# A transformer block's key projections, stick-breaking attention and latent attention in one block instead of three, on eight cores

## The chip, the cores and the metric

The kernel runs on the 8 cores of one Trainium2 chip, all with the same program and their own share of the queries. The metric is the device time in microseconds (us) of the slowest core.

## The reference, cut to what matters

One layer of an encoder: 2048 tokens, width 1024, float32. After a layer norm with modulation, one input projection gives queries, keys and values for 8 stick-breaking heads of width 64, and latents from which queries, keys and values of 8 latent heads come. Both attentions are causal.

```python
proj = h @ w_in[l]
sb_q, sb_k, sb_v, c_q, c_kv, k_rope = jnp.split(proj, split_at, axis=-1)
...
# stick-breaking, for each block of 128 queries:
z = einsum('bqhd,bkhd->bhqk', q_blk, k_pre) * (SB_HEAD_DIM ** -0.5)
log_keep = where(strict, log_sigmoid(-z), 0.0)
log_later = cumsum(log_keep, axis=3, reverse=True) - log_keep
w = where(strict, exp(log_sigmoid(z) + log_later), 0.0)
y = einsum('bhqk,bkhd->bqhd', w, v_pre)
...
# latent attention:
scores = (einsum(qn_blk, kn_pre) + einsum(qr_blk, kr_pre)) * (MLA_QK_DIM ** -0.5)
p = softmax(where(allowed, scores, finfo.min)); y = einsum(p, v_pre)
...
mix = concatenate([sb_y, mla_y]) @ w_o[l]
x = layer_norm(ALPHA * x + (1 + gate1) * mix)
x = layer_norm(ALPHA * x + (1 + gate2) * (square(relu(h2 @ w_up)) @ w_down))
```

## The kernel before

Each core projects keys and values of all tokens for itself and keeps them in its own scratch in HBM; queries (256 tokens per core, every eighth token), attention, output projection and MLP are made for its own tokens. Every product is made of high and low parts (`products`: three matmuls), so each result that leaves PSUM is copied by ScalarE (the high part), and VectorE or GpSimd subtracts it from the full value (the low part). Each engine runs a program written by hand that waits on semaphores; all loads and stores are issued by SyncE, in one order, on one queue.

The stages, each a `Scope` with its own `Block`, so that at its end all engines meet in a barrier, and then the scope's semaphores are cleared and all engines meet again:

1. `phase_begin`: modulation, own queries (stored in scratch), first group of 512 tokens.
2. `phase_keys`: four groups of 512 tokens. A group is 20 jobs: 4 latents (LAT), 4 stick-breaking key jobs (SBK), 4 stick-breaking value jobs (SBV, 24 matmuls each) and 8 short jobs for latent keys and values (LATE, 6 matmuls each). Jobs take turns in 5 PSUM banks; a bank is free when its low part is made (`job_low`). In the last group `order` mixes the last two SBV jobs among the LATE ones. Value tiles leave through two slots (`vals`): ScalarE's copy (L806) waits for the store that had the slot (`vals_stored`). The last stores are followed by loads of queries into `hq`, which held the low parts of the activations. Keys of stick-breaking heads 0 and 1 are loaded in the last group, once the group's SBK stores have landed; heads 2 and 3 only after the barrier, since their place `kv` is allocated then.
3. `phase_stick_breaking`: 40 units in a pipeline, a unit being one head's scores for 512 keys. A step issues the scores of unit k on TensorE (three PSUM banks `ps_z`), ScalarE's sigmoid (k-1), VectorE's scan with a multiply (k-2, L1213), GpSimd's difference that gives the weights (k-3), TensorE's transposes (k-4), the split by ScalarE and VectorE (k-5) and the product with the values (k-6). Five units make a head. `KEY_RING` holds keys of 4 heads (1 MB each), `VALUE_RING` values of 2 pairs of heads (2 MB each); SyncE loads the next when the last unit that uses a place is done. The stage ends with a wait for latent queries (`mq`, `mq_r`), `krot` and the first output weights (`down_raw`).
4. `phase_latent_attention`: scores of a head in 5 banks, minimum, exponential, transposes, values, with three heads in flight.
5. `phase_finish`: output projection, norm, MLP, norm.

Of the kernel before, what the change touches and what calls it, by code (L numbers as in the profile page):

```python
# [22 lines left out]
P = 128  # L23
# [45 lines left out]
class Scope:  # L69


    def __init__(self, nc, phase):
        self.nc, self.phase, self.ctx, self.sems = nc, phase, ExitStack(), []

# [15 lines left out]
    def sem(self, name):  # L90
        self.sems.append(self.nc.alloc_semaphore(f"{self.phase}_{name}"))
        return self.sems[-1]

    def block(self):
        return self.ctx.enter_context(self.nc.Block())
# [436 lines left out]

def head_keys(R, L, h):

    r = h % KEY_RING
    return R["wk"][r][:, 0:SEQ] if r < 2 else L["kv"][:, r - 2, :]


def load_head_keys(eng, W, R, L, h):

    eng.dma_start(head_keys(R, L, h).bitcast(F32), W["k"][h]).then_inc(R["k_loaded"][h % KEY_RING], 16)
# [9 lines left out]
def load_queries(eng, W, R, heads):  # L551

    for half in range(2):
        eng.dma_start(R["hq"][half * HD:(half + 1) * HD, heads, :].bitcast(F32), W["q"][heads].rearrange("h p t -> p h t")).then_inc(R["q_loaded"], 16)


def phase_keys(nc, T, W, R, A):
# [12 lines left out]
    with Scope(nc, "k") as s:  # L570
# [113 lines left out]
        def _(sp):  # L684
# [38 lines left out]
            for g in range(NG):  # L723
# [17 lines left out]
                if g == NG - 1:  # L741
# [320 lines left out]
def phase_stick_breaking(nc, T, W, R, L, F):  # L1062
# [5 lines left out]
    WARM_FIRST, WARM_STEP = 8, 2  # L1068
# [13 lines left out]
    with Scope(nc, "s") as s:  # L1082
# [22 lines left out]
        wo_loaded = s.sem("wo_loaded")  # L1105
# [16 lines left out]
        def _(sp):  # L1122

            def load_keys(h):
                if h >= KEY_RING:
                    sp.wait_ge(z_done, LAST_OF[h - KEY_RING] + 1)
                load_head_keys(sp, W, R, L, h)
# [5 lines left out]

# [911 lines left out]
```

## Time and profile before

| | |
|---|---|
| time, median of 2 runs | 861.65 us (858.66 to 864.63) |
| the profiled execution | 867.1 us; span of its slowest core (7) 865.4 us |
| spans of cores 0 to 7 | 852.5, 856.6, 855.3, 859.5, 851.3, 856.5, 857.3, 865.4 us |
| busy share | TensorE 84%, VectorE 58%, ScalarE 41%, GpSimd 29% |
| DMA | 169.61 MB, mean 196 GB/s over the span |

The stages on core 7: projections until 392, stick-breaking until 511, latent attention until 608, final stage until the end. In the profile's lines PE is TensorE's matmuls, PEld its weight loads, DVE VectorE, ACT ScalarE, POOL GpSimd, SP SyncE, and a q behind an engine's name is its sequencer. L805 is line 805 of the kernel. The text in square brackets is the idle time of the engine just before the instruction, with what ended it. All times are from the start of the span on core 7.

### The profile page before, as it was taken

Reading aid. Unit: us, or ns where it says so; the run is one execution under the profiler, and the core shown is the slowest. Engines: PE = TensorE matmul, PEld = TensorE weight load, DVE = VectorE, ACT = ScalarE, POOL = GpSimd, SP = SyncE. Lnnn points to the kernel's source line nnn. Section 1 sums busy time; section 2 is a strip of 40 time slices with the busy share of each in tenths; the row PEclk is TensorE's granted clock in tenths of the full one; section 3 lists DMA queues with packets and bytes.
Section 4 is the critical chain, followed back from the end, with each engine's and each line's share of the span. In section 5 each row is a group of like instructions: output and inputs, shape, how many; then the busy total and the mean of one; then the engine's idle time right before and its main releaser. Section 6 shows DMA issues by size and latency. Waiting matters only on the chain. (4 is left out here: it accounts for less than half of the span.)

```text
span 865.4 us, 13021 instructions; the slowest of 8 cores (851.3 to 865.4 us)
## 1 busy us (share of the span) xinstructions
PE 726.1 (84%) x4010; PEld 617.1 (71%) x4010; DVE 501.9 (58%) x771; ACT 355.6 (41%) x591; POOL 254.9 (29%) x193
## 2 busy tenths in 40 slices
PE   0857999899989999993885868998856989999992
PEld 0535887788778878872774757887745978999991
DVE  4574497747756773532897766775475272333326
ACT  3105533512331251231584536665533445555540
POOL 0004352401130140010553422354056682444420
PEclk9978999999999999996998899998886999999997
DMA  8995647878794681889969858530483544556401
GB/s 249 331 324 164 195 156 226 270 190 183 229 264 161 199 271 45 240 280 221 324 205 254 284 169 305 195 98 1 131 299 115 178 156 148 193 195 191 151 1 48
DMA packets 79154, 169.61 MB, mean 196 GB/s; under 512 B 4176, under 2 KB 44016, under 8 KB 75888
## 3 DMA queue, kind: packets, MB, share of 16 engines
q1 hardware_dynamic: 79088, 168.79, 63.3%
q8 instruction: 34, 0.56, 0.3%
q14 instruction: 32, 0.26, 0.1%
HBM read 129.71 MB, written 39.06 MB: 195 GB/s over the span
## 5 line engine op out<-in xcount | busy, mean ns | idle before, releaser
L1759 POOL TENSOR_TENSOR f_up_l<-f_up_raw,f_up_h 128x2048 fp32r<-128x2048 f32 x16 | 74.8, 4676 | 113.7 <-ACT f_up_h L1713 113.7
L1828 DVE TENSOR_TENSOR f_a_l<-f_act,f_a_h 128x256 fp32r<-128x256 f32 x32 | 30.2, 945 | 83.5 <-ACT f_a_h L1747 83.5
L105 PE MATMUL f_ps_u<-r_wk,f_up_h 128*128 128x256 f32 x256 | 72.9, 285 | 0.1
L106 PE MATMUL f_ps_u<-r_wk,f_up_l 128*128 128x256 f32 x256 | 72.8, 284 | 0.0
L107 PE MATMUL f_ps_u<-r_wk,f_up_h 128*128 128x256 f32 x256 | 72.8, 284 | 0.0
L1790 DVE TENSOR_TENSOR f_down_l<-r_down_raw,f_down_h 128x2048 fp32r<-128x2048 f32 x18 | 44.6, 2477 | 41.3 <-ACT f_down_h L1718 41.3
L105 PE MATMUL f_ps_d<-f_down_h,f_a_h 128*128 128x512 f32 x128 | 51.4, 401 | 4.8 <-DVE f_a_l L1828 4.8
L1718 ACT ACTIVATE f_down_h<-r_down_raw 128x2048 fp32r<-128x2048 f32 x20 | 38.3, 1913 | 33.8 <-PE f_ps_d L107 24.9
L106 PE MATMUL f_ps_d<-f_down_h,f_a_l 128*128 128x512 f32 x128 | 51.1, 399 | 0.0
L105 PE MATMUL a_ps<-a_h_h,a_wk_h 128*128 128x512 f32 x128 | 49.9, 390 | 1.4 <-PEq L82 1.4
L105 PEld LDWEIGHTS f_ps_u<-r_wk,f_up_h 128*128 128x128 f32 x256 | 49.7, 194 | 1.6 <-issue 0.5
L107 PE MATMUL f_ps_d<-f_down_l,f_a_h 128*128 128x512 f32 x128 | 50.7, 396 | 0.0
L105 PE MATMUL a_ps<-k_wv_h,a_h_h 128*128 128x512 f32 x128 | 50.4, 394 | 0.0
L850 POOL TENSOR_TENSOR r_hq<-a_h_f,a_h_h 128x512 fp32r<-128x512 f32 x24 | 30.5, 1283 | 67.2 <-ACT a_h_h L781 67.2
L106 PEld LDWEIGHTS f_ps_u<-r_wk,f_up_l 128*128 128x128 f32 x256 | 49.4, 193 | 1.1
L107 PE MATMUL a_ps<-k_wv_l,a_h_h 128*128 128x512 f32 x128 | 49.9, 390 | 0.0
L106 PE MATMUL a_ps<-k_wv_h,r_hq 128*128 128x512 f32 x128 | 49.9, 390 | 0.0
L107 PE MATMUL a_ps<-r_hq,a_wk_h 128*128 128x512 f32 x128 | 49.9, 389 | 0.0
L106 PE MATMUL a_ps<-a_h_h,a_wk_l 128*128 128x512 f32 x128 | 49.8, 389 | 0.0
L107 PEld LDWEIGHTS f_ps_u<-r_wk,f_up_h 128*128 128x128 f32 x256 | 49.4, 193 | 0.0
L850 POOL TENSOR_TENSOR k_lat_l<-a_h_f,k_lat_h 128x512 fp32r<-128x512 f32 x8 | 10.1, 1287 | 127.7 <-ACT k_lat_h L781 127.7
L799 ACT ACTIVATE k_keys<-a_ps 64x512 fp32r<-64x512 f32 x28 | 16.6, 592 | 75.7 <-PE a_ps L107 62.0
(308 smaller groups left out, 2034.4 us busy)
## 6 DMA issues: line engine op xcount, KB each, us to landing
a_raw<-ada_later SPq DMA_DIRECT2D x32, 512.0 KB, 5.2
v_scratch<-k_vals SPq DMA_DIRECT2D x32, 512.0 KB, 4.6
l_vpair<-v_scratch SPq DMA_DIRECT2D x8, 2048.0 KB, 11.8
f_up_raw<-w_up SPq DMA_DIRECT2D x16, 1024.0 KB, 5.6
r_down_raw<-w_down SPq DMA_DIRECT2D x16, 1024.0 KB, 5.8
k_scratch<-k_keys SPq DMA_DIRECT2D x28, 512.0 KB, 4.8
b_ada<-ada_first SPq DMA_DIRECT2D x8, 1024.0 KB, 16.4
a_x<-x SPq DMA_DIRECT2D x16, 512.0 KB, 9.2
```

What stands on the lines that cost most here:

```text
L105: pe.matmul(out, wh, xh, start=first, stop=False)
L106: pe.matmul(out, wl, xh, start=False, stop=False)
L107: return pe.matmul(out, wh, xl, start=False, stop=last)
L799: nc.scalar.activation(to[0:HD, 0, :], ps[0:HD, bank(g, j), :], ACT.Copy)
L850: nc.gpsimd.tensor_tensor(low_of(g, k), h_f[:, read(g, k) % F_RING, :], high_of(g, k).bitcast(F32), ALU.subtract).then_inc(turn_low, 1)
L1718: nc.scalar.activation(down_h[:, i % SLOTS, :, :], down_raw[:, i % SLOTS, :, :], ACT.Copy).then_inc(down_high, 1)
L1759: nc.gpsimd.tensor_tensor(up_l[:, i % SLOTS, :, :], up_raw[:, i % SLOTS, :, :], up_h[:, i % SLOTS, :, :].bitcast(F32), ALU.subtract).then_ ...
L1790: nc.vector.tensor_tensor(down_l[:, i % SLOTS, :, :], down_raw[:, i % SLOTS, :, :], down_h[:, i % SLOTS, :, :].bitcast(F32), ALU.subtract) ...
L1828: nc.vector.tensor_tensor(a_l[:, f % 3, :], act2[:, f % 2, :], a_h[:, f % 3, :].bitcast(F32), ALU.subtract).then_inc(al_made, 1)
```

## The change

- Stages 2, 3 and 4 share one `Block`: `Scope` takes an outer scope, which owns the semaphores, and a shared block. The barriers and clearings between these stages are gone; each stage returns a table of its semaphores (`K`, `S`), and each engine of the next one waits on those that it needs.
- PSUM: stick-breaking's three score banks lie where jobs had banks, so scores of unit n < 3 wait for `job_low`; the latent stage's banks are dealt so that each lies on one of stick-breaking's, with a wait of its own.
- `kv` is now allocated from the start and holds the low key weights `wk_l` first; keys of four heads are loaded in the last group of stage 2. In the final stage `up_h` lies there.
- The order of the last group's jobs: the fourth SBV job comes ahead of the last four LATE jobs. Queries of heads 0 and 1 are loaded behind its store, with a semaphore of their own (`first_q_loaded`).
- In stage 3 SyncE's order is: values 0 (once the stores that it reads have landed), queries of heads 2 to 7, values 1, tables, keys 4 and 5, values 2, `krot`, `mq_r`, keys 6 and 7, `mq`, values 3, latent keys 0 and 1, values 4, output weights.
- GpSimd makes `zeros` one step later, since its place held value tiles; mask columns stand in for zeros in the warming matmuls and in the scan's second operand, which the scan's bypass ignores. The first eight warming matmuls are gone.

```diff
@@ phase_keys
             if g < NG - 1:
                 return list(range(JOBS))
-            return list(range(SBV + 2)) + [LATE, LATE + 1, LATE + 2, LATE + 3, SBV + 2, LATE + 4, LATE + 5, SBV + 3, LATE + 6, LATE + 7]
+            return list(range(SBV + 2)) + [LATE, LATE + 1, SBV + 2, LATE + 2, LATE + 3, SBV + 3] + list(range(LATE + 4, JOBS))
...
-                    for h in range(2):
-                        load_head_keys(sp, W, R, None, h)
+                    for h in range(KEY_RING):
+                        load_head_keys(sp, W, R, h)
...
-                    if g == NG - 1 and j == LATE + 6:
-                        sp.wait_ge(job_done, seq(g, SBV + 3) + 1)
-                        load_queries(sp, W, R, slice(0, 2))
+                    if g == NG - 1 and j == LATE + 4:
+                        load_queries(sp, W, R, slice(0, 2), R["first_q_loaded"])
...
-            load_queries(sp, W, R, slice(2, HEADS))
-            for i in range(2):
-                sp.wait_ge(keys_stored[i], 16 * NG * 4)
-                sp.wait_ge(vals_stored[i], 16 * NG * 4)
-            sp.wait_ge(rot_stored, 16 * NG)
@@ phase_stick_breaking, SyncE
+            for i in range(2):
+                sp.wait_ge(K["vals_stored"][i], K["first_values"][i])
             load_values(0)
-            load_keys(2)
-            load_keys(3)
+            load_queries(sp, W, R, slice(2, HEADS), R["q_loaded"])
+            sp.wait_ge(K["job_done"], K["jobs"])
             load_values(1)
+            for i in range(2):
+                sp.wait_ge(K["keys_stored"][i], K["stores"])
...
+            sp.wait_ge(K["rot_stored"], K["rot_stores"])
             sp.dma_start(L["krot"]...)
...
+            load_keys(6)
+            load_keys(7)
             for half in range(2):
                 sp.dma_start(L["mq"]...)
-            load_keys(6)
-            load_keys(7)
+            load_values(3)
             for i in range(2):
-                sp.dma_start(F["down_raw"]...)
-            load_values(3)
+                sp.wait_ge(K["vals_stored"][i], K["stores"])
             load_keys(HEADS)
             load_keys(HEADS + 1)
             load_values(4)
-            sp.wait_ge(l_loaded, 16 * 6)
-            sp.wait_ge(wo_loaded, 16 * 2)
+            for i in range(2):
+                sp.dma_start(F["down_raw"]...)
@@ ScalarE
+                if k == HIGH:
+                    for i in range(2):
+                        act.wait_ge(K["vals_stored"][i], K["stores"])
@@ VectorE
+            dve.wait_ge(K["job_done"], K["jobs"])
@@ GpSimd
-            nc.gpsimd.memset(zeros[:, :].bitcast(F32), 0.0).then_inc(zeros_made, 1)
+            pool.wait_ge(K["job_done"], K["jobs"])
...
+                if k == MUL + 1:
+                    for i in range(2):
+                        pool.wait_ge(K["vals_stored"][i], K["stores"])
+                    nc.gpsimd.memset(zeros[:, :].bitcast(F32), 0.0).then_inc(zeros_made, 1)
@@ TensorE
+                if n < Z_BANKS:
+                    pe.wait_ge(K["job_low"], K["jobs"] - 4 + n)
...
+                if n == 0:
+                    pe.wait_ge(K["job_low"], K["jobs"])
+                    pe.wait_ge(K["turn_read"], K["turns"])
...
-            pe.wait_ge(zeros_made, 1)
-            warm(WARM_FIRST)
-            pe.wait_ge(R["q_loaded"], 32)
+            pe.wait_ge(R["first_q_loaded"], 32)
@@ phase_latent_attention, SyncE
-            load_keys(2)
-            load_keys(3)
+            for h in (2, 3):
+                sp.wait_ge(S["z_done"], S["heads_scored"][HEADS - 4 + h])
+                load_keys(h)
+            sp.wait_ge(S["pv_done"], S["units"])
             load_values(1)
@@ TensorE (the other engines wait in the same way)
+                    if k == 0:
+                        pe.wait_ge(S["left_made"], S["units"])
+                        pe.wait_ge(S["l_loaded"], 16 * 6)
+                        pe.wait_ge(S["tables_made"], HEADS)
@@ build_program
+        R["kv"] = r.sb("kv", [P, 2, SEQ], F32R)
+            A["wk_l"] = R["kv"][:, :, :].rearrange("p a (k n) -> p (a k) n", n=SBW)
+            begun = ExitStack()
+            shared = begun.enter_context(nc.Block())
+            K = phase_keys(nc, T, W, R, A, r, shared)
...
+            S = phase_stick_breaking(nc, T, W, R, L, F, K, r, shared)
+            phase_latent_attention(nc, T, W, R, L, F, S, r, shared)
+            begun.close()
```

## Rows read from the trace of the kernel before

**Rows 1.** TensorE's timeline at joint 1: start, duration, line, operation
```profile
391.90 0.39 PE L107 MATMUL a_ps<-k_wu_l,k_lat_h 128*128 128x512 f32 x1
406.79 2.47 PE L1310 MATMUL s_ps_y<-s_zeros 128*128 128x256 f32 x10 [14.50 <-POOL s_zeros L1228]
409.06 1.05 PE L1262 MATMUL s_ps_z<-r_wk,r_hq 128*128 128x512 f32 x2
...
421.98 0.47 PE L1293 MATMUL s_ps_y<-s_zeros 128*128 128x512 f32 x1
```

**Rows 2.** ScalarE's timeline ahead of and behind joint 1
```profile
378.83 0.60 ACT L806 ACTIVATE k_vals<-a_ps 128x512 fp32r<-128x512 f32 x1 [5.61 <-DMA v_scratch<-k_vals]
...
385.00 0.60 ACT L806 ACTIVATE k_vals<-a_ps 128x512 fp32r<-128x512 f32 x1 [3.87 <-DMA v_scratch<-k_vals]
...
394.20 0.60 ACT L806 ACTIVATE k_vals<-a_ps 128x512 fp32r<-128x512 f32 x1 [1.37 <-DMA v_scratch<-k_vals]
...
412.19 1.56 ACT L1167 ACTIVATE s_ps_z<-s_ps_z 128x512 f32<-128x512 f32 x3
```

**Rows 3.** SyncE's timeline: when loads and stores were issued
```profile
366.26 0.80 SPq L541 DMA_DIRECT2D r_wk<-k_scratch  x2
369.42 1.38 SPq L712 DMA_DIRECT2D v_scratch<-k_vals  x2
...
395.69 0.33 SPq L712 DMA_DIRECT2D v_scratch<-k_vals  x1
...
406.11 0.38 SPq L548 DMA_DIRECT2D l_vpair<-v_scratch  x1
```

**Rows 4.** DMAs issued at 369.4, 395.7, 393.0, 406.1, 396.1: KB each, us to landing
```profile
v_scratch<-k_vals SPq DMA_DIRECT2D x2, 512.0 KB, 9.4
...
v_scratch<-k_vals SPq DMA_DIRECT2D x1, 512.0 KB, 9.0
...
r_hq<-q_scratch SPq DMA_DIRECT2D x2, 256.0 KB, 5.1
...
l_vpair<-v_scratch SPq DMA_DIRECT2D x1, 2048.0 KB, 11.8
...
r_hq<-q_scratch SPq DMA_DIRECT2D x2, 768.0 KB, 13.7
```

**Rows 5.** TensorE's timeline inside stick-breaking, where it stood idle
```profile
446.43 0.70 PE L1262 MATMUL s_ps_z<-r_wk,r_hq 128*128 128x512 f32 x2 [1.67 <-DVE s_left_a L1213]
...
456.67 0.70 PE L1262 MATMUL s_ps_z<-r_wk,r_hq 128*128 128x512 f32 x2 [1.33 <-DVE s_left_a L1213]
...
473.85 1.19 PE L1262 MATMUL s_ps_z<-l_kv,r_hq 128*128 128x512 f32 x2 [8.27 <-DMA l_kv<-k_scratch]
...
490.83 0.47 PE L1293 MATMUL s_ps_y<-s_zeros 128*128 128x512 f32 x1 [1.63 <-DMA l_vpair<-v_scratch]
```

**Rows 6.** TensorE's timeline at joint 2
```profile
511.57 0.47 PE L1538 MATMUL m_ps_s<-r_wk,l_mq 128*128 128x512 f32 x1 [3.04 <-PEq L82]
```

**Rows 7.** Stretches: length, each engine's busy time, granted clock, DMA share, GB/s
```profile
368.00:380.00 12.00, 11.06 (x51) 8.86 (x50) 3.56 (x6) 5.52 (x10) 1.99 (x2) 1.00 0.93 302
442.10:473.80 31.70, 20.48 (x140) 17.64 (x138) 27.14 (x33) 19.35 (x37) 15.46 (x19) 0.91 0.97 236
474.00:491.00 17.00, 14.43 (x81) 11.96 (x82) 12.21 (x15) 8.23 (x15) 6.81 (x8) 0.87 1.00 334
...
392.00:435.00 43.00, 25.59 (x146) 21.57 (x144) 23.46 (x37) 16.12 (x29) 13.44 (x18) 0.80 1.04 283
...
512.60:515.60 3.00, 3.00 (x8) 2.35 (x8) 0.44 (x1) 0.00 (x0) 0.00 (x0) 0.50 0.74 232
```

**Rows 8.** Timeline at joint 3: GpSimd's last operation and TensorE's first
```profile
606.90 0.72 POOL L1465 TENSOR_TENSOR r_y<-m_y_all,m_shares 64x256 f32<-64x256 f32 x1 [0.20 <-POOL m_y_all L1461]
...
608.94 3.75 PE L1849 MATMUL f_ps_t<-r_ident,r_mod 128*128 128x128 f32 x16 [4.71 <-PEq L82]
```

**Rows 9.** GpSimd's timeline: weights of the second and third unit
```profile
416.63 2.09 POOL L1244 TENSOR_TENSOR s_w<-s_left_a 128x512 f32<-128x512 f32 x2
```

More of the change, by code:

```diff
@@ L548, in load_pair_values, with load_queries, phase_keys @@
     eng.dma_start(L["vpair"][:, pair % VALUE_RING, :, :].bitcast(F32), source).then_inc(R["v_loaded"][pair % VALUE_RING], 16)
-def load_queries(eng, W, R, heads):
+def load_queries(eng, W, R, heads, loaded):
     for half in range(2):
-        eng.dma_start(R["hq"][half * HD:(half + 1) * HD, heads, :].bitcast(F32), W["q"][heads].rearrange("h p t -> p h t")).then_inc(R["q_loaded"], 16)
-def phase_keys(nc, T, W, R, A):
+        eng.dma_start(R["hq"][half * HD:(half + 1) * HD, heads, :].bitcast(F32), W["q"][heads].rearrange("h p t -> p h t")).then_inc(loaded, 16)
+def phase_keys(nc, T, W, R, A, r, shared):
     BANKS = 5
@@ L569, in phase_keys @@
     F_RING = A["h_f"].shape[1]
-    with Scope(nc, "k") as s:
+    with Scope(nc, "k", r, shared) as s:
         x = A["x"]
@@ L1059, in _, with phase_stick_breaking @@
                     mm.then_inc(job_done, 1)
-def phase_stick_breaking(nc, T, W, R, L, F):
+        last_value = value_slot(NG - 1, SBV + 3)
+        return {
+            "job_done": job_done, "job_low": job_low, "jobs": NG * JOBS, "turn_read": turn_read, "turns": NG * TURNS,
+            "keys_stored": keys_stored, "vals_stored": vals_stored, "rot_stored": rot_stored, "stores": 16 * NG * 4, "rot_stores": 16 * NG,
+            "first_values": [16 * sum(v % 2 == i for v in range(last_value + 1)) for i in range(2)],
+        }
+def phase_stick_breaking(nc, T, W, R, L, F, K, r, shared):
     KEEP, SCAN, MUL, TURN, HIGH, LOW, VALUES, Y_LOW = 1, 2, 3, 4, 5, 5, 6, 7
@@ L1081, in phase_stick_breaking @@
     HALF = P // 2
-    with Scope(nc, "s") as s:
+    with Scope(nc, "s", r, shared) as s:
         sq = R["hq"]
@@ L1335, in phase_latent_attention @@
     HALF = P // 2
-    with Scope(nc, "m") as s:
+    with Scope(nc, "m", r, shared) as s:
         vpair = L["vpair"]
@@ L1536, in product @@
                 keys = slice(j * TG, (j + 1) * TG)
-                key = head_keys(R, L, h)[:, keys]
+                key = head_keys(R, h)[:, keys]
                 pe.matmul(out, mq[:, h, at:at + width], key, start=True, stop=False, skip_group_check=True)
@@ L1545, in turn @@
                 for b in range(4):
-                    mm = pe.transpose(ps_t[:, u % 2, b, :], weights(h, u)[:, b * P:(b + 1) * P], R["ident"][:, :])
+                    mm = pe.transpose(ps_t[u % 2][:, b, :], weights(h, u)[:, b * P:(b + 1) * P], R["ident"][:, :])
                 mm.then_inc(turned, 1)
             def slot_free(h, u):
+                if h == 0 and u == A0:
+                    pe.wait_ge(S["low_made"], S["units"])
                 if u >= 2:
@@ L1560, in values @@
                 pe.wait_ge(low_made, n + 1)
+                if h == 0 and u == A0:
+                    pe.wait_ge(S["y_sum_made"], HEADS)
                 if u == A0:
@@ L1604, in _ @@
                     at_least(pe, b_exp, k)
-                    product(ps_s[:, B, :], k, 0, P, 0, True).then_inc(b_done, 1)
+                    if k == 0:
+                        pe.wait_ge(S["low_made"], S["units"] - 2)
+                    product(ps_b[:, :], k, 0, P, 0, True).then_inc(b_done, 1)
                 if made(k - 1):
```

98 lines of the change are left out of this document (56 added, 42 removed).

## The prediction, made before the change was run

> **What bounds the kernel now.** I read the page first: TensorE is busy 84% of the span, so only stretches in which it stands still, or runs at half clock, can be worth anything; the page's chain of waits covers the last stage only, which the change leaves alone but for one buffer. I therefore followed TensorE's timeline over the three joints that the change touches, then asked of each engine and of SyncE's queue what ended last there. All times are of core 7, the slowest.
> Joint 1, key projections to stick-breaking: the last projection matmul starts at 391.90, the next one at 406.79, the first score at 409.06 and the first value step at 421.98 [rows 1]. So TensorE is idle for 14.5 us and the pipeline behind it needs another 12.9 us to fill. ScalarE's last copy of the stage is at 394.20 and its first sigmoid at 412.19 [rows 2]. SyncE issues the last store at 395.69 and the first load of the next stage at 406.11 [rows 3]; that store took 9.0 us to land [rows 4], so 404.7, and 1.4 us of clearing and barrier follow. What ends last at this joint is thus a store's landing and the joining of all engines on it, no compute.
> Inside stick-breaking a step (one unit of 512 keys) takes (456.67 - 446.43)/5 = 2.05 us, and VectorE's scan and subtraction fill it. Two waits break this: 8.27 us on a key load before the scores at 473.85, and 1.63 us on a value load before 490.83 [rows 5]. There the DMA queue is the bound.
> Joint 2, to the latent attention, leaves TensorE idle for 3.04 us [rows 6], and it then runs for 3.0 us at granted clock 0.50, 1.2 GHz [rows 7]. Joint 3, to the final stage: GpSimd's last operation ends at 606.90 + 0.72 = 607.62, TensorE starts at 608.94 [rows 8].
>
> **The change part by part.** The profiled execution took 867.1 us (865.4 of span and 1.7 around it), 5.4 more than the median of 861.65; the terms below are differences, so they are taken off either.
>
> *The joints' barriers go, the stores' waits stay, but each stands on one engine.* GpSimd now waits for every value store before it makes zeros and the second unit's weights; ScalarE waits for the same ahead of its step 5 (the fifth sigmoid and the first split are behind that); SyncE's first value load waits only for the stores it reads. TensorE's first scores wait for two heads of queries, and for the banks that the last jobs leave. The order of the last twelve jobs is changed so that the last product that reads the activations comes four small jobs before the end, which lets those queries load early.
>
> *Keys of four heads, not two, are loaded at 366.26, and that has a price.* The value stores follow on the same queue. The first two value stores were issued at 369.42 [rows 3] and landed 9.4 us later [rows 4]; ScalarE needs the first one's slot and stood still until 378.83 [rows 2]. Two more heads are 2.1 MB; from 368 to 380 the queue moved 302 GB/s at a busy share of 0.93 [rows 7], so those stores land 6.9 us later, at 385.8. The row shows the store landing behind the loads.
> By the Trainium skill, "DMA: Bandwidth & Descriptors", section "Queues, rings and completion order", each DMA engine takes descriptors in ring order although completions are not ordered by issuing engine; by the first half the whole 6.9 us is paid, by the second a part may be overtaken, which is the first rival below.
> From there the two value slots set the pace. One turn of a slot (copy, subtraction, store, landing) is 385.00 - 378.83 = 6.2 us [rows 2], of which some 4.5 is the landing. Values 3, 5, 7 of the stage are then at 385.8, 392.0, 398.2, and the last, value 8, 1.7 us on, at 399.9, against 394.20 before. TensorE would be held too (a bank is freed only by the subtraction), by 2 to 3 us, but that stays under the values' chain. The first queries are issued behind value 6's store, at about 395.7, and take 5.1 us as before [rows 4]: 400.8. ScalarE is free at 400.5. So the first score comes at 400.8 for 409.06: a gain of 8.3 us, and the fill runs as before if nothing in it is later.
> Three things could be. The second unit's weights at 416.63 [rows 9] would be due at 408.3; the last store goes at 401.6 and lands by 406.1 at 4.5 us, by 410.6 at the 9.0 of rows 4: cost 0 to 2.3, I take 0, as the queries of the other six heads no longer share the queue with it. The first value load goes at 402.0 and takes 11.8 us [rows 4]: 413.8, due at 421.98 - 8.3 = 413.7: just in time. The other six heads of queries (1.6 MB) are behind it, 5.2 to 6.7 us at 302 to 236 GB/s, so at about 420, and are due three steps after the first value step, at most 6.1 us on, 419.8; steps of the fill can be shorter. I take 1.0 us lost, bounds 0 and 4.
> Joint 1: +8.3 - 1.0 = 7.3 us (bounds 3 to 15, the latter with no price for the keys).
>
> *Order of loads inside stick-breaking.* The keys of heads 6 and 7 now come ahead of the latent queries (2.1 MB), and the output projection's first weights (2.1 MB) go behind the last value load. At 236 GB/s (442.1 to 473.8 [rows 7]) the key load lands 8.9 us earlier, 464.9 for 473.8; TensorE stood ready at 473.85 - 8.27 = 465.6, so that wait goes. Late next is the value load of heads 6 and 7. It landed at 490.8; 2.1 MB fewer ahead of it at 334 GB/s [rows 7] is 6.3 us: 484.5. Without any wait it would be used at: the scores of head 6 one head's five steps after 456.67, 466.9, and six steps more, 479.2. So 5.3 of the 11.6 us lost now remain and 6.3 are gained (bounds 0, if the queue moves its bytes no sooner than now, and 11.6, if neither wait is left). SyncE also waits for head 7's keys to be free ahead of the latent queries, but those are not used before the latent stage.
>
> *Joint 2* has no barrier: +3.0 us. Banks that the last steps of stick-breaking still hold are asked for one by one, and those steps are done when their turn comes. The 3.0 us at half clock did 1.5 us of work; TensorE is thinly used before the joint either way, so I take half: +0.8. Together 3.8 (bounds 2.5 and 4.5). The output weights (6.3 us of the queue) now lie ahead of the keys of latent head 2, which the third head of that stage uses; the work of two heads hides them.
>
> *Joint 3* keeps the block's barrier and loses the clearing of semaphores and one barrier, out of 1.3 us: +0.4 (0 to 1.0). The clearing moves to the program's end, at most 0.5 us there, in the same bounds. Mask columns in place of zeros for the warming matmuls and as the scan's unused operand: same shapes, nothing. The first eight warming matmuls go, inside the idle stretch, nothing.
>
> Sum: 7.3 + 6.3 + 3.8 + 0.4 = 17.8 us. 861.65 - 17.8 = 843.9, so 844 (849.3 against the profiled 867.1). Two per cent of the median is 17.2 us: the line is at 844.4, almost on the forecast, and about this is what a measurement of this kernel can tell from no change.
>
> **The rivals.**
> *Stores are not held up by the key loads* (chance 0.17): the 6.9 us is not paid, or the queue has room (its busy share was 0.93 there, not 1). The first score then follows the last job closely, joint 1 gains 7.3 + 6.9 = 14.2, total 24.7: 837. For it: in mid-stage a slot's turn leaves only 4.5 us for a landing. Against: the first value stores needed 9.4 us just behind two heads of keys.
> *Stick-breaking stays bound by its queue* (0.20): bytes moved forward meet a queue that is full from 392 to 435 (busy share 1.04 [rows 7]), values for heads 6 and 7 arrive no sooner after their order is given, the 6.3 us are not gained: 11.5 in all, 850.
> *The landing of stores becomes the bound, and it ends slower* (0.05): two slots, two turns from 385.8 and a last landing on which GpSimd and ScalarE wait, with loads always in the same queue. Each us by which a landing exceeds 4.5 costs three. The gain is used up at 4.5 + 17.8/3 = 10.4 us; at 13.7, the slowest landing at this joint (queries) [rows 4], the loss is 9.8: 871. For it: stores at the joint took up to 9.0. Against: in mid-stage they took the 4.5 of a slot's turn.
> By the Trainium skill, "Perfetto Trace Analysis", section "DMA Instruction — HWDGE (DVE, Sync)", the semaphore's own write waits for the data's and can be surprisingly late when the target is HBM; no row here parts the two.
> *The joint does not open* (0.04): waits spread over five engines come to the same moment as the barrier, first score near 405; gain some 8, 854.
>
> **How the numbers follow.** My forecast, a gain of 13 to 22 us (840 to 849), has 0.52; the rest, 0.02, is what I have not thought of. The likeliest time is 844. From 835 to 853 lie the forecast, the second rival and most of the first: 0.86 less the first's tail, about 8 in 10. Faster by over 2%: the forecast's better part 0.30, the first rival 0.17, others 0.02, so 0.49. Within 2%: the rest of the forecast, the second and fourth rival and the near part of the third, 0.48. Slower by over 2%: 0.03.
>
> **What would show it.** In the profile after: the first value copy that waits for a store at 385 to 387 rather than 378.8 (right), at 379 (first rival); first score 8 us earlier relative to the projections, with ScalarE's last value copy just ahead; a TensorE wait on key or value loads that remains once, at head 6's values, of about 5 us, and none before head 6's scores; no gap between the last value product and the first latent score. The number would be wrong if the slowest core is another one than that which was late in the projections, or if the wait for head 2's queries is far over 4 us.

## The result, and the profile after

The changed kernel takes 855.7 us (median of 11 runs, 851.09 to 896.84) where the kernel before took 867.53 beside it (10 runs, 858.66 to 924.86): a ratio of 0.9889, 95% interval 0.9845 to 0.9932. That is 9.6 us of gain (13.4 to 5.9), not 17.8. The profiled execution took 850.76 us, its slowest core, now core 5, 849.2.

I compared stretches of all eight cores, since a single core's can mislead. In the table each number is the mean of eight cores of one profiled execution, worked out from TensorE's timelines. "First score" runs from the last projection's end to the first score, "fill" from there to the first value step, "stick-breaking" from there to the last value product; the sum is of these three. Some cores of a few of these executions show a lower granted clock, which lengthens their projections or their final stage; neither is in the table, nor is what does not bear on an experiment.

```
                               first score  fill  stick-br.   sum   joint 2  latent  joint 3
before                            15.0      12.5     83.3    110.8     3.0     92.6     4.7
changed                            7.2      15.8     81.9    104.9    -0.1     92.1     3.7
E0 changed, again                  6.2      16.5     83.0    105.7    -0.1     91.8     3.7
E1 old order of loads              6.5      16.7     87.1    110.3
E2 two heads of keys early         2.0      15.8     93.1    110.9
E3 last key stores later           6.2      12.4     87.4    106.0
E4 queries in two loads            7.7      16.0     80.0    103.7
E5 latent queries last             7.9      16.1     78.1    102.1
E6 queue dealt by need             7.0      13.1     74.8     94.9    -0.1     92.3     3.7
E7 warming matmuls in the wait     7.5      16.3     82.6    106.4
E8 second joint alone             14.9      12.2     83.7    110.8    -0.2     92.2     3.7
E9 before, two loads by need      15.3      12.9     74.4    102.6     3.0     94.3     4.7
E10 E6 again                       7.2      13.2     74.9     95.3    -0.1     92.0     3.7
E11 E8 and E9 together            16.2      12.3     74.5    103.0    -0.2     91.9     3.7
```

TensorE of the changed kernel, core 5, over joint 1 (answers to [rows 1]; in brackets the idle time before and what ended it):

```profile
387.89 0.40 PE L109 MATMUL a_ps<-k_wu_l,k_lat_h 128*128 128x512 f32 x1
396.74 0.77 PE L1333 MATMUL s_ps_y<-r_mask 128*128 128x256 f32 x2 [8.45 <-DMA r_hq<-q_scratch]
397.31 1.05 PE L1280 MATMUL s_ps_z<-r_wk,r_hq 128*128 128x512 f32 x2
...
413.50 0.77 PE L1316 MATMUL s_ps_y<-s_zeros 128*128 128x512 f32 x1 [4.05 <-DMA l_vpair<-v_scratch]
...
421.00 0.69 PE L1280 MATMUL s_ps_z<-r_kv,r_hq 128*128 128x512 f32 x2 [0.36 <-DMA r_hq<-q_scratch]
```

The first score comes 9.0 us behind the last projection for 16.8 on core 7 before. What TensorE waits for here is no longer the barrier but the queries of heads 0 and 1 (8.45 us, 4.9 to 8.5 on the eight cores). And two waits are new: 4.05 us for the first load of values and 0.36 for the queries of head 2. On the eight cores these are 2.1 to 4.0 us (mean 3.0) and 0.4 to 3.0 (mean 1.7).

ScalarE there (answers to [rows 2]):

```profile
379.20 0.60 ACT L802 ACTIVATE k_vals<-a_ps 128x512 fp32r<-128x512 f32 x1 [10.81 <-DMA v_scratch<-k_vals]
...
385.12 0.60 ACT L802 ACTIVATE k_vals<-a_ps 128x512 fp32r<-128x512 f32 x1 [2.80 <-DMA v_scratch<-k_vals]
...
393.80 0.60 ACT L802 ACTIVATE k_vals<-a_ps 128x512 fp32r<-128x512 f32 x1 [1.58 <-DMA v_scratch<-k_vals]
...
401.02 1.07 ACT L1179 ACTIVATE s_ps_z<-s_ps_z 128x512 f32<-128x512 f32 x2
```

SyncE's issues on core 5 (answers to [rows 3]; the second column is how long the issue itself took):

```profile
362.24 0.80 SPq L543 DMA_DIRECT2D r_wk<-k_scratch  x2
363.08 1.38 SPq L543 DMA_DIRECT2D r_kv<-k_scratch  x2
364.58 1.83 SPq L714 DMA_DIRECT2D v_scratch<-k_vals  x2
...
390.09 1.30 SPq L556 DMA_DIRECT2D r_hq<-q_scratch  x2
391.50 0.52 SPq L707 DMA_DIRECT2D k_scratch<-a_wk_h  x1
392.22 0.33 SPq L714 DMA_DIRECT2D v_scratch<-k_vals  x1
393.79 0.37 SPq L707 DMA_DIRECT2D k_scratch<-a_wk_h  x1
395.28 0.32 SPq L714 DMA_DIRECT2D v_scratch<-k_vals  x1
396.07 0.57 SPq L550 DMA_DIRECT2D l_vpair<-v_scratch  x1
396.70 9.27 SPq L556 DMA_DIRECT2D r_hq<-q_scratch  x2
406.08 0.95 SPq L550 DMA_DIRECT2D l_vpair<-v_scratch  x1
```

And the landings of what was issued from 362 to 369 and from 396 to 397 (answers to [rows 4]; KB each, us from issue to landing):

```profile
r_kv<-k_scratch SPq DMA_DIRECT2D x2, 1024.0 KB, 12.3
v_scratch<-k_vals SPq DMA_DIRECT2D x2, 512.0 KB, 14.5
...
l_vpair<-v_scratch SPq DMA_DIRECT2D x1, 2048.0 KB, 17.2
r_hq<-q_scratch SPq DMA_DIRECT2D x1, 768.0 KB, 19.7
```

The first value load took 17.2 us, for 11.8 in [rows 4]: four stores of 512 KB were issued in the 4.6 us ahead of it. In the mean of the eight cores it took 15.4 us, for 11.4 before; on all eight, four stores were still in flight when it was issued, and before none. The issue of the queries behind it held SyncE for 9.27 us.

Farther on, TensorE on core 5 (answers to [rows 5, 6, 8]): one wait for the queue is left in stick-breaking, at the values of heads 6 and 7, none at the keys of head 6; the next line is joint 2 (no bracket, no idle time), the last one joint 3.

```profile
478.73 0.77 PE L1316 MATMUL s_ps_y<-s_zeros 128*128 128x512 f32 x1 [3.67 <-DMA l_vpair<-v_scratch]
...
497.28 0.47 PE L1572 MATMUL m_ps_a<-r_wk,l_mq 128*128 128x512 f32 x1
...
593.99 3.65 PE L1896 MATMUL f_ps_t<-r_ident,r_mod 128*128 128x128 f32 x16 [3.75 <-PEq L2024]
```

Stretches of core 5 (columns as in [rows 7]): the queue while the first value stores wait, TensorE's clock at joint 2, and behind the new wait for values.

```profile
366.00:378.00 12.00, 12.00 (x54) 9.90 (x53) 2.07 (x4) 2.38 (x4) 0.00 (x0) 1.00 1.00 369
...
497.40:500.40 3.00, 3.00 (x14) 2.33 (x15) 1.86 (x7) 0.60 (x1) 0.00 (x0) 1.00 0.99 351
413.50:417.50 4.00, 4.00 (x16) 3.60 (x17) 0.00 (x0) 0.58 (x1) 0.30 (x1) 0.50 1.07 200
```

At joint 2 the granted clock stays at 1.00, 2.4 GHz. Behind the 4.05 us wait it is 0.50, 1.2 GHz, and 16 matmuls fill 4 us.

### The profile page after: what moved, and what is told of

It is laid out like the page before. It is cut to its first block and busy times, and to the rows that moved or that the text cites. A ratio compares the mean times of both kernels' runs of the same rounds, so it can differ in the third digit from the quotient of the medians.

```text
span 849.2 us, 12952 instructions; the slowest of 8 cores (837.2 to 849.2 us)
## 1 busy us (share of the span) xinstructions
PE 726.6 (86%) x4002; PEld 616.7 (73%) x4002; DVE 500.1 (59%) x771; ACT 355.7 (42%) x591; POOL 255.3 (30%) x193
## 5 line engine op out<-in xcount | busy, mean ns | idle before, releaser
L1806 POOL TENSOR_TENSOR f_up_l<-f_up_raw,r_kv 128x2048 fp32r<-128x2048 f32 x16 | 74.9, 4680 | 110.8 <-ACT r_kv L1760 110.8
L107 PE MATMUL f_ps_u<-r_wk,r_kv 128*128 128x256 f32 x256 | 73.3, 286 | 0.1
L109 PE MATMUL f_ps_u<-r_wk,r_kv 128*128 128x256 f32 x256 | 73.2, 286 | 0.0
L107 PEld LDWEIGHTS f_ps_u<-r_wk,r_kv 128*128 128x128 f32 x256 | 49.9, 195 | 1.6 <-issue 0.5
L108 PE MATMUL a_ps<-a_h_h,r_kv 128*128 128x512 f32 x128 | 49.8, 389 | 0.0
L109 PEld LDWEIGHTS f_ps_u<-r_wk,r_kv 128*128 128x128 f32 x256 | 49.8, 195 | 0.0
L846 POOL TENSOR_TENSOR k_lat_l<-a_h_f,k_lat_h 128x512 fp32r<-128x512 f32 x8 | 10.2, 1294 | 128.0 <-ACT k_lat_h L777 128.0
## 6 DMA issues: line engine op xcount, KB each, us to landing
l_vpair<-v_scratch SPq DMA_DIRECT2D x8, 2048.0 KB, 14.2
```

Of the source, the lines that this page charges most:

```text
L107: pe.matmul(out, wh, xh, start=first, stop=False)
L108: pe.matmul(out, wl, xh, start=False, stop=False)
L109: return pe.matmul(out, wh, xl, start=False, stop=last)
L846: nc.gpsimd.tensor_tensor(low_of(g, k), h_f[:, read(g, k) % F_RING, :], high_of(g, k).bitcast(F32), ALU.subtract).then_inc(turn_low, 1)
L1806: nc.gpsimd.tensor_tensor(up_l[:, i % SLOTS, :, :], up_raw[:, i % SLOTS, :, :], up_h[:, i % SLOTS, :, :].bitcast(F32), ALU.subtract).then_ ...
```

## The experiments

**E0, the changed kernel again.** Of the 13.2 us between the mean spans (856.8 and 843.6), 2.8 lie in the projections ahead of the change's joints.

> The changed kernel once more, unaltered, for a second trace and a closer ratio. Read as the mean of eight cores, the first trace has 7.2 us from the last projection to the first score, 15.8 from there to the first value step, 81.9 to the last value product, 104.9 in all (before: 15.0, 12.5, 83.3, 110.8). Theory Q (SyncE's queue is the bound from the end of the projections until head 2 of stick-breaking; an opened joint turns into waits on the first value load and on queries): these four numbers come again within 1 us each, ratio to before 0.985 to 0.993. Rival N (the 2.8 us that the projections themselves were shorter is part of the gain and comes from the new job order): projections again end 2 to 4 us earlier than before's on this chip, ratio nearer 0.985.

Measured: 861.51 us, ratio 0.9881 (0.9838 to 0.9923). The last projection ends at 392.7, where it was 387.3 in the first profile and 390.1 before: those 2.8 us belong to no part of the change. Over the fourteen profiles of the table the last projection ends at 387.3 to 394.2 with the new order of jobs and at 390.1 to 395.5 with the old. The sum came again within 0.8 us.

**E1, the old order of loads in the middle of stick-breaking.**

```diff
-            load_keys(6)
-            load_keys(7)
             (latent queries mq)
+            load_keys(6)
+            load_keys(7)
+            (first output weights)
             load_values(3)
```

> The changed kernel with the loads inside stick-breaking in the old order: latent queries ahead of the keys of heads 6 and 7, output weights ahead of the values of heads 6 and 7. If the new order earns what I forecast, the stretch from first value step to last value product grows by 6 us (81.9 to 88), and a wait of 6 to 8 us on keys stands again before the scores of head 6. By theory Q as the traces now have it, the new order earned some 4.7 and the rest of the stretch was lost elsewhere: 81.9 to between 85 and 87.5. If the order earns nothing because the queue moves its bytes no sooner: within 1 us of 81.9.

Measured: 867.11 us, ratio 0.9931 (0.9874 to 0.9988); the sum is 4.6 us above E0's. The wait for the keys of head 6 is back, at 6.2 to 10.2 us; on core 2:

```profile
474.30 1.19 PE L1280 MATMUL s_ps_z<-r_kv,r_hq 128*128 128x512 f32 x2 [8.49 <-DMA r_kv<-k_scratch]
```

So the order earns 4 to 5 us. And what is left without it, 110.3, is hardly better than the 110.8 of before: *with the old order of loads, opening joint 1 earns 0.5 us,* which is less than the 0.8 between the two profiles of the changed kernel.

**E2, keys of two heads early, as before.**

```diff
-                    for h in range(KEY_RING):
+                    for h in range(2):
                         load_head_keys(sp, W, R, h)
...
             load_values(0)
+            load_keys(2)
+            load_keys(3)
             load_queries(sp, W, R, slice(2, HEADS), R["q_loaded"])
```

> The changed kernel with the keys of heads 2 and 3 loaded behind the first values, ahead of the queries of heads 2 to 7, instead of beside those of heads 0 and 1 in the last projection group. Rival K (the early keys are the cost): value stores are no longer held up, the last store goes 4 to 5 us earlier, the first score 2 to 4 us earlier, first values land 4 us earlier, and the sum from last projection to last value product falls by 4 us from 104.9. Theory Q: the same bytes have to pass the same queue before head 2's scores; the first value step comes 3 to 4 us earlier, but the wait for head 2's queries grows from 1.7 to 6 us or more, and the sum stays within 2 us of 104.9 or rises.

Measured: 865.62 us, ratio 0.9968 (0.9925 to 1.0011). The key loads do hold up the stores: without two heads of them the first score comes 4.2 us earlier than in E0 (2.0 for 6.2), and the first value store behind the loads takes 7.6 us in the mean of eight cores, as in the kernel before (7.8), for 14.2 in the changed one. But the keys are in the queue later, and all of it is given back and more; core 2:

```profile
399.82 0.47 PE L1335 MATMUL s_ps_y<-r_mask 128*128 128x256 f32 x2 [1.55 <-DMA r_hq<-q_scratch]
...
416.02 0.47 PE L1318 MATMUL s_ps_y<-s_zeros 128*128 128x512 f32 x1 [3.39 <-DMA l_vpair<-v_scratch]
431.44 1.19 PE L1282 MATMUL s_ps_z<-r_kv,r_hq 128*128 128x512 f32 x2 [9.71 <-DMA r_hq<-q_scratch]
```

**E3, the last two stores of latent keys behind the first value load.**

```diff
+                    if g == NG - 1 and j in (LATE + 4, LATE + 6):
+                        continue          # stored by the next stage
...
             load_values(0)
+            K["store_last_keys"](sp)
             load_queries(sp, W, R, slice(2, HEADS), R["q_loaded"])
```

> The changed kernel with the last two key stores (1 MB in all, needed only by latent heads) issued behind the first value load instead of ahead of it. Theory Q: every byte taken from in front of the first value load brings it forward: 1 MB at the 250 GB/s of that stretch is 4 us, so it lands 3 to 4 us earlier, the wait of 3.0 us on it nearly goes, the last value store lands earlier too, and the sum falls from 104.9 to 100 to 102. Rival K, or a bound by the fill of the pipeline itself: the first value step moves by less than 1 us and the sum stays within 1 us of 104.9.

Measured: 861.62 us, ratio 0.9895 (0.9815 to 0.9975). The wait for the first values is gone on seven cores (0.9 us on core 4), the load takes 11.8 us in the mean for 15.4, and the fill is back at 12.4 us: 1 MB of stores ahead of that load is what made it late. But the same 1 MB is now ahead of the queries of head 2, and they wait for 4.2 to 8.9 us; core 2:

```profile
393.87 0.77 PE L1340 MATMUL s_ps_y<-r_mask 128*128 128x256 f32 x2 [2.81 <-DMA r_hq<-q_scratch]
...
406.32 0.47 PE L1323 MATMUL s_ps_y<-s_zeros 128*128 128x512 f32 x1
...
417.32 1.19 PE L1287 MATMUL s_ps_z<-r_kv,r_hq 128*128 128x512 f32 x2 [6.88 <-DMA r_hq<-q_scratch]
```

The sum, 106.0, is E0's.

**E4, queries of heads 4 to 7 behind the second value load.**

```diff
-            load_queries(sp, W, R, slice(2, HEADS), R["q_loaded"])
+            load_queries(sp, W, R, slice(2, 4), R["q_loaded"])
...
             load_values(1)
+            load_queries(sp, W, R, slice(4, HEADS), R["late_q_loaded"])
```

> The changed kernel, with the load of the queries of heads 2 to 7 cut in two: heads 2 and 3 stay ahead of the second load of values, heads 4 to 7 go behind it with a semaphore of their own. Theory that the shared queue is what costs (each megabyte ahead of a landing delays it): the wait for queries ahead of the scores of head 2 (0.4 to 3.0 us on the eight cores of the changed kernel, 1.7 in the mean) goes to nothing, nothing else moves, and the time from the last projection to the last value product falls by 1 to 2 us from 105 to 106. Rival, that this wait only stands in for another that comes due at the same place (the first load of values, which landed late): that time stays within 0.5 us.

Measured: 859.92 us, ratio 0.9913 (0.9878 to 0.9948). No core waits for the queries of head 2 any more. The first values are late as before the edit (waits of 1.0 to 4.3 us, the load 15.1 us in the mean for 15.4): what makes them late is not the bytes behind them. The sum is 1.2 to 2.0 us lower than in the two runs of the changed kernel; in the whole time it can't be seen.

Two costs come out from under the wait for queries. From the first value step to that of head 1 it is 7.1 us on the three cores whose clock stays at 1.00 in the four microseconds behind that step, as in the kernel before (7.3), and 8.6 to 9.4 us on the five where it is 0.50 to 0.70: there the slower clock costs 1.6 to 2.3 us. And the mask tables are now behind the moved queries: ScalarE waits for them on every core (1.1 to 5.7 us), and head 2 takes 12.7 us for 10.6.

**E5, the latent queries behind the last values.**

```diff
-            (latent queries mq)
             load_values(3)
+            (latent queries mq)
```

> The changed kernel, with the loads of the latent attention's queries moved behind the last load of values (heads 6 and 7). Theory that the wait that is left at the values of head 6 (0 to 5.4 us on the eight cores, 2.7 in the mean, and 1.2 more in the head behind it) is this queue's order and nothing else: it goes, the stretch of stick-breaking from its first value product to its last falls from 82 or 83 us to about 78.5, and the kernel gains 3 to 4 us. Rival: the key tiles ahead of it are as much to blame and the wait stays at 1 to 3 us, or the latent attention's first scores now wait for their queries: the gain is under 1 us.

Measured: 857.66 us, ratio 0.988 (0.9831 to 0.9929). The wait for the values of heads 6 and 7 is gone on every core, the stretch falls from 82 or 83 us to 78.1 and the latent stage keeps its 92.1. In the whole time this is still inside the interval.

**E6, the queue dealt by need,** E3, E4 and E5 together with two more changes: the last key stores go behind the second value load, not the first, and the mask tables are asked for six steps later.

```diff
             load_values(0)
-            load_queries(sp, W, R, slice(2, HEADS), R["q_loaded"])
+            load_queries(sp, W, R, slice(2, 4), R["q_loaded"])
             sp.wait_ge(K["job_done"], K["jobs"])
             load_values(1)
+            K["store_last_keys"](sp)
+            load_queries(sp, W, R, slice(4, HEADS), R["late_q_loaded"])
+            load_keys(4)
...
+            load_values(3)
             (latent queries mq)
-            load_values(3)
```

> The changed kernel with its queue dealt by when each transfer is needed: first values, queries of heads 2 and 3, second values, then the last two stores of key pairs, then the queries of heads 4 to 7, the keys of head 4, and so on, and the latent attention's queries behind the last values. Theory of the shared queue: the wait for the first values (3.0 us in the mean) goes, as it did with the last key stores later, and so do those for queries and for the values of head 6. From the last projection: first score 6 to 7 us, first value product 12.3 us later, stretch 75.5 to 79 us, 94 to 98 us in sum against 105 to 106, and a ratio to the kernel before of 0.976 to 0.980. Rival, that the bytes are too many in these 35 us whatever their order: one wait takes the place of another (keys of head 4, or values of heads 2 and 3) and the sum stays above 103 us.

Measured: 851.81 us against 869.09, ratio 0.9743 (0.9706 to 0.978). SyncE's issues on core 5:

```profile
392.90 2.83 SPq L714 DMA_DIRECT2D v_scratch<-k_vals  x2
395.88 0.37 SPq L550 DMA_DIRECT2D l_vpair<-v_scratch  x1
396.30 3.47 SPq L556 DMA_DIRECT2D r_hq<-q_scratch  x2
400.18 0.38 SPq L550 DMA_DIRECT2D l_vpair<-v_scratch  x1
400.66 9.82 SPq L1064 DMA_DIRECT2D k_scratch<-a_wk_h  x2
```

Landings of what was issued from 394 to 399, and of the second value load and the moved stores from 399 to 402:

```profile
l_vpair<-v_scratch SPq DMA_DIRECT2D x1, 2048.0 KB, 11.5
v_scratch<-k_vals SPq DMA_DIRECT2D x1, 512.0 KB, 3.9
...
l_vpair<-v_scratch SPq DMA_DIRECT2D x1, 2048.0 KB, 15.4
...
k_scratch<-a_wk_h SPq DMA_DIRECT2D x1, 512.0 KB, 17.2
```

The first value load is issued as early as in the changed kernel (395.88 and 396.07), but takes 11.5 us for 17.2. The store that takes 17.2 us is now one that nobody waits for. On TensorE of core 5 the first value step has no wait ahead of it, and no wait for a DMA is left until the latent stage (on six others 0.3 to 1.9 us for the first values, and on three 2.0 to 2.6 for the keys of head 6):

```profile
407.63 0.47 PE L1326 MATMUL s_ps_y<-s_zeros 128*128 128x512 f32 x1
...
482.39 0.47 PE L1582 MATMUL m_ps_a<-r_wk,l_mq 128*128 128x512 f32 x1
```

The load takes 12.1 us in the mean of eight cores. The sum falls by 10 to 11 us to 94.9. E3, E4 and E5 by their sums are worth 0, 1.2 to 2.0 and 2.8 to 3.6 alone: at the first joint the queue hands each wait to the next in it, until the order is right for all.

**E7, twelve matmuls that compute nothing ahead of the first value step.**

```diff
+                if n == 0:
+                    warm(WARM_AHEAD)      # 12
```

> The changed kernel with 12 matmuls that compute nothing put ahead of the first value step, where TensorE stands 2 to 4 us for the first load of values. Theory that the first head is slow (10.0 to 12.6 us from the first value product to that of head 1, against 7.3 in the kernel before) because the granted clock falls to 0.50 behind that wait: the clock stays at 1.00 there on cores where it fell, and the first head takes 1 to 2 us less. Rival, that the first head is slow because of its transfers (queries of head 2) alone: its time stays as it is, and the kernel is the same or up to 1 us slower.

Measured: 860.23 us, ratio 0.9915 (0.9878 to 0.9952), sum 106.4: no gain; the first head takes 12.6 us in the mean, for 11.0 and 11.2 in the changed kernel. The clock still fell on five of eight cores (in the changed kernel on six, and on all eight in E0). Core 5 and core 3, the four microseconds behind the first value step (granted clock is the third column from the right):

```profile
419.90:423.90 4.00, 4.00 (x21) 3.48 (x20) 0.65 (x2) 1.18 (x2) 1.03 (x1) 0.66 1.07 207
...
423.20:427.20 4.00, 3.82 (x29) 3.33 (x27) 3.12 (x5) 2.09 (x4) 2.37 (x3) 1.00 1.06 215
```

and TensorE at the first value step and at head 2's scores, first core 5, then core 3:

```profile
419.63 0.47 PE L1317 MATMUL s_ps_y<-s_zeros 128*128 128x512 f32 x1 [2.21 <-DMA l_vpair<-v_scratch]
...
427.22 0.71 PE L1281 MATMUL s_ps_z<-r_kv,r_hq 128*128 128x512 f32 x2 [1.88 <-DMA r_hq<-q_scratch]
...
422.90 0.47 PE L1317 MATMUL s_ps_y<-s_zeros 128*128 128x512 f32 x1
...
430.49 0.70 PE L1281 MATMUL s_ps_z<-r_kv,r_hq 128*128 128x512 f32 x2 [3.47 <-DMA r_hq<-q_scratch]
```

On core 3 the clock stayed at 1.00, and TensorE waited 1.6 us longer for the same queries. From the first value step to head 2's scores it is 7.6 us on both. In the changed kernel too the two cores at 1.00 (3 and 6) waited longest, 3.0 and 2.9 us. The slower clock cost nothing there, as the landing decides; in E4, where no such landing was left to wait for, it cost 1.6 to 2.3 us.

**E8, the second joint alone, in the kernel before.** Stick-breaking and the latent stage share a block, nothing else.

```diff
+            shared = begun.enter_context(nc.Block())
+            S = phase_stick_breaking(..., shared)
+            phase_latent_attention(..., S, r, shared)
```

> The kernel before, with stick-breaking and the latent attention in one block and nothing else of the change: the key projections keep their own block, the loads keep their order. Forecast's step for this joint: 3.0 us between the last value product and the first latent score go to nothing (-0.1 in the changed kernel), and 0.5 to 0.8 us come from the granted clock that does not fall over it; the joint ahead of stick-breaking stays at 15.0 + 12.5 us, the wait for the keys of head 6 stays at 6 to 8.5 us, and the ratio to the kernel before is 0.9955 to 0.9965. Rival: the latent attention's first products now wait for something that the barrier hid, and its stretch of 92.6 us grows by as much as is saved; ratio 1.000.

Measured: 867.17 us, ratio 0.9968 (0.992 to 1.0017). The joint goes from 3.0 to -0.2 us, the latent stretch from 92.6 to 92.2, the block's other end from 4.7 to 3.7; nothing else moves. In the whole time it can't be seen, as the interval holds 1.

**E9, the kernel before with its barriers, two groups of loads moved.**

```diff
-            (latent queries mq)
             load_keys(6)
             load_keys(7)
-            (first output weights)
             load_values(3)
+            (latent queries mq)
+            (first output weights)
```

> The kernel before with all its barriers, where only two groups of loads are moved in the middle of stick-breaking: the latent attention's queries and the output weights go behind the load of the last values. Theory that the queue's order there is worth most by itself: the wait ahead of the scores of head 6 (6.1 to 8.5 us on all eight cores) goes and so do 1 to 3 us in the heads behind it, the stretch from the first value product to the last falls from 83.3 to 75 to 77 us, everything else stays, and the ratio is 0.990 to 0.993, as good as the whole change. Rival: the transfers moved are then late themselves at the latent attention, whose first score waits for its queries (joint of 3.0 us grows by 3 us or more), or the barrier does: the ratio is 0.996 or above.

Measured: 863.08 us against 870.29, ratio 0.9939 (0.9889 to 0.999). On no core is there a wait for a DMA in stick-breaking, and the stretch is 74.4 us: 8.9 less than before, nearly twice what the change got from its own order. But 1.7 us come back in the latent stage. Core 0 of E9 at joint 2, TensorE's timeline and then the first 6 us of the latent stage:

```profile
495.04 0.77 PE L1538 MATMUL m_ps_s<-r_wk,l_mq 128*128 128x512 f32 x1 [3.04 <-PEq L82]
```

```profile
495.00:498.00 3.00, 2.96 (x7) 2.41 (x8) 0.07 (x2) 0.00 (x0) 0.00 (x0) 0.50 0.82 262
498.00:501.00 3.00, 3.00 (x8) 2.04 (x8) 1.67 (x1) 0.00 (x0) 0.00 (x0) 0.52 1.06 341
```

and in the kernel before, core 0, over the same 6 us:

```profile
499.30:502.30 3.00, 3.00 (x8) 2.39 (x9) 0.06 (x2) 0.00 (x0) 0.00 (x0) 0.59 0.70 224
502.30:505.30 3.00, 2.96 (x11) 1.86 (x9) 2.22 (x2) 0.00 (x0) 0.00 (x0) 0.84 0.98 412
```

The clock stays at half for longer, and the 1.7 us go with that on all cores of both kernels. In E9 the granted clock over the first 6 us of the latent stage is 0.50 or 0.51 on seven cores, whose stage takes 94.4 to 94.6 us, and 0.76 on core 4, with 92.9. Before it is 0.72 on seven cores, with 91.3 to 92.7, and 0.54 on core 3, with 94.2. Why it comes back later on some, behind the same 3.04 us, no run tells.

**E10, E6 again.**

> The same kernel as in the run with the queue dealt by need, again, on the chip of these runs: the ratio to the kernel before comes out at 0.971 to 0.978 again and the sum from the last projection to the last value product at 94 to 96 us, if the gain is of the order of the queue. If it was of that chip or of that day's projections, the ratio goes back to above 0.98.

Measured: 851.89 us against 870.29, ratio 0.9833 (0.9779 to 0.9887), above what was expected; the sum is 95.3, as expected. The sums say that the gain is the order's and repeats to 0.4 us; by the ratios it is 1.7 to 2.6%. Against the changed kernel's 0.9881 and 0.9889 only the first of the two is clear of the intervals. Two cores (2 and 3) wait 2.3 and 2.4 us for the keys of head 4, which no core did in E6.

**E11, E8 and E9 together:** barrier at joint 1, none at joint 2, the loads by need.

> The kernel before with two parts: stick-breaking and the latent attention in one block, and the latent attention's queries and the output weights behind the last values. The joint from the key projections keeps its barrier. From the last projection: 15.0 us to the first score, 12.3 to 12.9 to the first value product, 74.4 to the last, no gap to the latent attention, and its stretch back at 92 us (it was 94.3 with the loads by need behind a barrier). Theory that the parts add up: 12 to 13.5 us off the kernel before, a ratio of 0.984 to 0.987, and the joint from the projections is then worth 7 us more, which is what the queue dealt by need has over this kernel. Rival, that the latent attention stays at 94 us because its keys are late rather than its clock low: 10 us, a ratio of 0.988 or above.

Measured: 857.65 us against 876.45, ratio 0.9839 (0.9761 to 0.9918). The latent stretch is back at 91.9, so E9's 1.7 us were the barrier's, by the clock behind it, not late keys. E6 and E10, with joint 1 open, have sums of 94.9 and 95.3 where E9 and E11, with its barrier, have 102.6 and 103.0: opening joint 1 is worth 7.3 to 8.1 us where the queue lets it. This stands on the profiled stretches; in the whole time E11's 0.9839 lies above E6's 0.9743, with intervals that overlap, and is the same as E10's 0.9833.

## Why the prediction was wrong, and which of its steps held

The gain was about half of the forecast: 17.8 us (13 to 22) and a time of 844 were forecast, 9.6 us and 855.7 came. Of the distance between the two times, 5.9 us are the kernel before itself, 867.53 us here for 861.65. The waits that it named were found, but the largest term, joint 1, was mis-sized by 6 us.

*Stores behind four heads of keys: right.* Stores were to land 6.9 us later; the first two took 14.5 us for 9.4, so 5.1, on a queue that was now full (busy share 1.00 at 369 GB/s); the first one in the mean of eight cores 14.2 for 7.8, so 6.4. The sign that the prediction named must be read against the projections: the copy that waits came at 379.20, the time given for the first rival, but on a core whose last projection is 4.0 us earlier. It stands 9.1 us ahead of the projections' end, for 13.5 before, behind a wait of 10.81 us for 5.61. The first rival, that stores are not held up, falls with these rows and with E2. By the Trainium skill, "DMA: Bandwidth & Descriptors", section "Two DMAs through the same engine are not ordered", descriptors within one queue of one DMA engine start in order but are pipelined; the trace agrees with the first half (5.1 of the 6.9 us are paid), and E3 and E6 show it for the first values.

*First score 8.3 us earlier: right.* It came 7.8 earlier, and 8.8 in E0. It follows the landing of the first queries (5.1 us, as forecast), not ScalarE's last copy, which ended 2.9 us sooner; the forecast had the two 0.3 us apart.

*First value load "just in time", cost 0: this is the step that failed.* Its issue was forecast 9.7 us behind the last projection, and came at 7.8 on core 5. Its 11.8 us were read from [rows 4], where it left behind a barrier, with no store in flight. In the changed kernel it took 17.2, as the stores that the barrier used to wait out are in the queue ahead of it. The fill grew by 3.3 us. With 1 MB of them taken away the fill is 12.4 again (E3), and the load takes 11.8 in E3 and 12.1 in E6, for 15.4 in the changed kernel and 11.4 before (means of eight cores); with fewer bytes behind it, it stays at 15.1 (E4).

*Queries of heads 2 to 7, 1.0 us: too low.* The wait for them is 1.7 in the mean, but head 0 took 11.0 us for 7.3, of which 0.3 come back in the next, so 3.4: where the clock fell behind the new wait the head ran slower and waited less for the same landing, which hides a part (E4 and E7). So joint 1 earned 7.8 - 3.3 - 3.4 = 1.1 us, not 7.3.

*Order of loads, 6.3 us: the mechanism right, the size too large.* It earned 4.6 by E1 and 83.3 + 3.4 - 81.9 = 4.8 by the two profiles. No wait was left ahead of head 6's scores and one at its values (3.7 us on core 5, 2.7 in the mean, where 5.3 was said). The forecast took core 7 for the kernel: its stretch was 86.2 us, the mean of eight 83.3, so that there was less to gain, 8.9 us by E9's 74.4.

*Joint 2, 3.8 us: right.* 3.1 at the joint and 0.5 in the latent stage; E8 shows the same alone. *Joint 3, 0.4:* 1.0, the upper bound.

The terms make 1.1 + 4.8 + 3.6 + 1.0 = 10.5 us, against 10.4 between the profiles' stretches from the last projection to the final stage (211.1 and 200.7) and 9.6 in the ratio.

*The second rival,* stick-breaking stays bound by its queue (850, a gain of 11.5), was half right: the queue was the bound, but at the first head, not at the sixth. *The third,* stores that land late, did not happen in its form: the last value copy came 5.5 us behind the last projection, for 1.9 before, so the two slots kept their pace; but stores did take 9.2 us in the median from 388 to 414, and what this held up was the load behind them. *The fourth,* the joint does not open (854, a gain of 8), is the nearest in its number, but by another way: joint 1 was worth almost nothing, yet the first score did come earlier, and what it gained was lost behind it.

## What to carry to other kernels

The duration of a transfer that was read just behind a barrier is that of a queue without stores in flight (11.4 us here, and 15.4 without the barrier): when a barrier is taken away, count the bytes that are then ahead of it, and deal the whole queue again by when each transfer is needed. Opening joint 1 was worth 0.5 us with the old order and 7 to 8 with the queue dealt by need, so the two are one change. Moving two groups of loads alone, with every barrier kept, shortened stick-breaking by 8.9 us (E9). Size a term by the mean of all cores, since the slowest one of a profiled execution is late in its own way.

## What the runs showed that was not expected

- At the first joint a wait on the queue is handed on and grows: with the 3.0 us of wait gone from the first values, head 2 waited 4.2 to 8.9 us for its queries instead of 0.4 to 3.0 (E3); with the first score 4.2 us earlier it waited 7.1 to 10.7 us (E2).
- When the queue is full, SyncE's instruction to issue a load takes long itself: 9.27 us for queries in the changed kernel, 9.82 us for two stores in E6; all that is behind it in the program is held up. Over the 9.3 us of the first the busy share of the DMA engines was 1.03, at 292 GB/s.
- Behind a wait of 2 to 4 us at the first value step the granted clock fell to 0.50 on some cores and not on others (in the changed kernel after 4.05 us on core 5 and after 2.1 us on core 0, not after 2.2 us on core 3), and with 12 matmuls ahead of it it fell on five cores.
- Such a fall cost nothing where a later landing decided (E7: 7.6 us on both cores), and 1.6 to 2.3 us in one head where no landing was waited for (E4).
